# mLSTM numerators with tokens on partitions, layer norm by batch-norm statistics and transposes back, queries and keys in sixteen 32x32 parts of the array

**Profiler page.** The page is one execution under the profiler, slowest core; times in us unless marked ns, Lnnn a source line. Parts: engine busy times, 40 slices in busy tenths (PEclk is TensorE's granted clock), DMA queues, the critical chain, the costliest instruction groups (busy, mean ns, idle before and its releaser), DMA issues.

```text
span 1763.2 us, 16314 instructions
## 1 busy us (share of the span) xinstructions
PE 1593.7 (90%) x6293; PEld 974.8 (55%) x6293; DVE 601.1 (34%) x974; ACT 496.4 (28%) x944; POOL 167.2 (9%) x158
## 2 busy tenths in 40 slices
PE   4898998999999899967889999779799988999998
PEld 2454554666565544546555545455455546566655
DVE  1332005446530202366430144551533014645410
ACT  2301235334510114352211212550201343444300
POOL 1000001101100000043026000000100001111000
PEclk9899999999999999988999999899899999999999
DMA  6424232243413321254037222451222221212221
GB/s 195 143 96 163 101 116 96 96 151 136 143 48 96 124 96 48 96 190 169 0 121 185 102 80 77 150 195 48 60 96 96 95 96 49 96 72 72 96 85 47
DMA packets 96691, 185.97 MB, mean 105 GB/s; under 512 B 4880, under 2 KB 21680, under 8 KB 96624
## 3 DMA queue, kind: packets, MB, share of 16 engines
q1 hardware_dynamic: 87368, 158.40, 26.2%
q0 software_dynamic: 8640, 26.46, 4.7%
q10 hardware_dynamic: 616, 0.16, 0.1%
HBM read 164.47 MB, written 20.54 MB: 105 GB/s over the span
## 4 chain that ended last, share of the span: by engine, by line
PE 84%; DVE 8%; ACT 4%; issue 2%; DMA 2%; SPq 1%; DVEq 0%; ACTq 0%
PE acc L520 68%; PE mix L520 14%; DMA ring<-in_w_mod 1%; DVE dx L1640 1%; PE acc L585 1%; DVE hT L1571 1%; DVE rd L1553 1%; DVE fqk L1676 1%; PE mix L950 1%; DMA cst<-in_c_k_g 1%; DVE mix L1392 1%; ACT cp L1317 0%; DVE rstd L1687 0%; DVE gat L1655 0%; ACT cpt L1323 0%
## 5 line engine op out<-in xcount | busy, mean ns | idle before, releaser
L520 PE MATMUL acc<-hT,ring 128*128 128x385 f32 x1664 | 549.0, 492 | 15.8 <-DVE hT L1399 14.4
L520 PEld LDWEIGHTS acc<-hT,ring 128*128 128x128 f32 x1664 | 317.9, 192 | 244.7 <-issue 22.9
L520 PE MATMUL acc<-z,ring 128*128 128x385 f32 x512 | 166.8, 487 | 2.8 <-ACT rstd L1022 1.8
L520 PEld LDWEIGHTS acc<-z,ring 128*128 128x128 f32 x512 | 96.6, 189 | 73.0 <-issue 5.1
L520 PE MATMUL mix<-qs,ring 128*128 128x256 f32 x512 | 112.8, 381 | 7.8 <-DVE qs L1555 7.8
L520 PEld LDWEIGHTS mix<-qs,ring 128*128 128x128 f32 x512 | 96.8, 190 | 28.6 <-issue 15.7
L1411 DVE SCALAR_TENSOR_TENSOR y<-acc,modv,y 128x128 f32 x64 | 23.4, 413 | 216.3 <-PE acc L520 216.3
L520 PE MATMUL acc<-ring,hT 128*128 128x512 f32 x192 | 84.5, 602 | 0.0
L520 PE MATMUL acc<-xc,bd 128*128 128x385 f32 x128 | 53.6, 539 | 16.0 <-DVE hT L1571 8.4
L520 PEld LDWEIGHTS acc<-ring,hT 128*128 128x128 f32 x192 | 37.0, 194 | 47.4 <-issue 47.4
L1499 DVE SCALAR_TENSOR_TENSOR pm<-pm,fl 64x384 f32<-64x384 f32 x2 | 1.1, 551 | 179.0 <-ACT fl L1187 179.0
(11 more groups left out here) (297 smaller groups left out, 2037.6 us busy)
## 6 DMA issues: line engine op xcount, KB each, us to landing
ring<-in_w_mod SPq DMA_DIRECT2D x48, 1024.0 KB, 7.3
ring<-in_a_w_in SPq DMA_DIRECT2D x32, 1024.0 KB, 7.5
ring<-in_state_mlstm_C SPq DMA_DIRECT2D x16, 1024.0 KB, 7.7
out_new_C<-cst POOLq DMA_DIRECT2D x32, 512.0 KB, 3.2
ring<-in_a_w_out SPq DMA_DIRECT2D x16, 1024.0 KB, 7.8
ring<-in_c_w_in SPq DMA_DIRECT2D x16, 1024.0 KB, 7.2
ring<-in_b_w_in SPq DMA_DIRECT2D x12, 1024.0 KB, 6.5
ring<-in_b_w_out SPq DMA_DIRECT2D x4, 1024.0 KB, 6.5
```

What stands on the lines that cost most here:

```text
L520: return nc.tensor.matmul(out, lhsT=lhsT, rhs=rhs, start=start, stop=stop)
```

**Old kernel.**

| | us |
|---|---|
| median of 3 runs (1761.43 to 1765.12) | 1764.15 |
| profiled execution, its own time | 1764.88 |
| its span on the core | 1763.2 |
| PE busy | 1593.7 (90% of the span) |
| DVE busy | 601.1 (34%) |
| ACT busy | 496.4 (28%) |

**Computes.**

```python
q = headwise(xc, wq); k = headwise(xc, wk); v = headwise(xm, wv)   # 4x4 blocks on the diagonal
for d in (0, 1):                                                   # forward, backward
    s   = (q @ k.T) * exp(dmat - m_t)
    num = s @ v + w_inter * (q @ C0[d])                            # C0: 512 x 512 state, latent tokens only
    den = sum(s) + w_inter * (q @ n0[d])
    h_d = num / max(abs(den), exp(-m_t))
hsum = h_0 + h_1
hn   = layernorm(hsum over the 512 channels of the head) * out_g
y    = ((hn + skip * xc) * silu(z)) @ w_out
```

**Modification.** Four things change in the mLSTM layers.

- Queries and keys use only the 32x32 blocks on the diagonal of each 128x128 matrix. `queries_keys` makes sixteen matmuls with 32 rows and 32 columns, each in its own part of the array: rows 32k..32k+31 go to `mix` bank k, block g to partitions 32g. The channels of `aq` and `ak` therefore stand in another order, and C0 and n0 are loaded in that order: 8 DMAs for a chunk of C0 where there were 2, and 16 for n0 where there was 1. ACT copies two banks (770 columns) at once.
- Numerators have tokens on partitions: the stationary operand is a 128x128 block of `qs` or `pm`, the moving one 512 columns of C0 or `vtok`. Latent tokens go to `mix` banks 4 and 5, context tokens to an `acc` tile (`N_CTX`).
- The layer norm works along the free dimension: DVE's `bn_stats` and `bn_aggr` give mean and variance, ACT the square root of three numbers a partition, DVE the reciprocal and the normalised tile in SBUF (`hn3`). ACT preloads its tables for the square root and the exponential ahead of use.
- `head_turn` transposes back, three 128x128 transposes to an `acc` tile, four tiles a head, and DVE applies gain and skip as it moves each out.

```diff
-VECTORS = 15
+VECTORS = 30
-            phases += [("z", l, 4, 16), ("gate", l, 0, 3), ("pre", l, 0, 12), ("cols", l, 0, 1)]
+            phases += [("z", l, 4, 16), ("gate", l, 0, 3), ("pre", l, 0, 4), ("cols", l, 0, 1)]
-                phases += [(f"rest{h}", l, 0, 14 if h < AH - 1 else 2)]
-            phases += [("out", l, 4, 8)]
+                phases += [(f"rest{h}", l, 0, 9 if h < AH - 1 else 1)]
+            phases += [("turned", l, 0, 4), ("out", l, 4, 8)]
...
-        N_QN, N_ST, N_LATE, N_N, N_MEAN, N_Q, N_SQ, N_K = 0, 1, 5, 9, 10, 11, 15, 16
+        N_QN, N_ST, N_LATE, N_N, N_CTX, N_V, N_TURN, N_K = 0, 1, 5, 9, 10, 11, 14, 18
@@ SyncE: n0 and C0 @@
-            rows(sp, V_N0, i["state_mlstm_n"])
+            for g in range(G):
+                for k in range(HT):
+                    sp.dma_start(vrow[k:64:HT, seg(V_N0 + g * GR, GR)],
+                                 i["state_mlstm_n"].rearrange("a j d h (g k p) -> g k (a j d h) p", g=G, k=HT)[g, k]
+                                 ).then_inc(vec_in, 16)
...
+                        for d in range(2):
+                            for n in range(G):
+                                sp.dma_start(
+                                    ring[g % 2][seg(n * GR, GR), seg(d * 2048, 2048)].rearrange("p (k n) -> p k n", k=HT),
+                                    i["state_mlstm_C"][0, j, d, h].rearrange("(g k p) n -> g p k n", g=G, k=HT)[n]
+                                ).then_inc(ring_full[g % 2], 16)
@@ TensorE @@
+            def queries_keys(l, h, m):
+                if m == 0:
+                    pe.wait_ge(bd_ready, H + 1)
+                    if H:
+                        pe.wait_ge(p_ready, 2 * H)
+                        pe.wait_ge(a_ready, H)
+                else:
+                    pe.wait_ge(qk_moved, 4 * H + 2)
+                for k in range(HT):
+                    r = slice(GR * k, GR * k + GR)
+                    for g in range(G):
+                        ins = mm(mix[GR * g:GR * g + GR, seg(k * 512, W)], bd4[r, m, g, r], xc3[r, HT * h + g, :],
+                                 True, True)
+                ins.then_inc(qk_ready, 1)
@@ head(): before the broadcast @@
-                    pe.wait_ge(hs_moved, HT * H)
+                pe.wait_ge(qk_moved, 4 * H + 4)
+                if H:
+                    pe.wait_ge(num_moved, 2 * H)
@@ head(): numerators @@
-                            mm(out[e][:, LAT:W], c04[:, d, k, v[e]], qs3[d][:, k, :], d == 0 and k == 0, False)
+                            mm(out[t], qs3[d][:, k, (t - 1) * P:t * P], c04[:, d, k, :], d == 0 and k == 0, False)
+                for t in (1, 2):
+                    for s in (1, 2):
+                        ins = mm(out[t], pm[0][:, seg(s * 256 - P + (t - 1) * P, P)], vtok3[:, s, :], False, s == 2)
+                    ins.then_inc(num_ready, 1)
+                mm(bank(headtile(l, h, N_CTX)), pm[0][:, 0:P], vtok3[:, 0, :], True, True).then_inc(acc_ready, 1)
+            def head_turn(l, h):
+                pe.wait_ge(num_moved, 2 * H + 2)
+                moved(pe, headtile(l, h, N_CTX))
+                for e in range(HT):
+                    transposes(turntile(l, h, e), [
+                        (lambda ps, t=t: ps[:, seg(TOK[t], P)], hn3[:, t, e * P:(e + 1) * P]) for t in range(NT)])
@@ order on TensorE, in mlstm() @@
                     head(l, h)
-                    head_mean(l, h)
-                        qkv(l, h + 1, 0)
-                    head_square(l, h)
-                        qkv(l, h + 1, 1)
+                        queries_keys(l, h + 1, 0)
+                        values(l, h + 1)
+                    head_turn(l, h)
+                        queries_keys(l, h + 1, 1)
+                        context_keys(l, h + 1)
@@ ScalarE: copies of the numerators and the four squares go; in head() after the two exponentials @@
+                nc.scalar.preload_act_table(ACT.Sqrt)
+                nc.scalar.activation(hstd, mvar[:, 1::2], ACT.Sqrt, bias=eps[:, 0:1]).then_inc(std_ready, 1)
@@ order on ScalarE @@
                     head(l, h)
+                    head_norm(l, h)
+                        queries_keys(l, h + 1, 0)
+                        values(l, h + 1)
+                        nc.scalar.preload_act_table(ACT.Exp)
+                        queries_keys(l, h + 1, 1)
+                        context_keys(l, h + 1)
@@ VectorE, in place of subtract, reciprocal and multiply over 385 x 4 columns @@
+                for n, t in enumerate((1, 2, 0)):
+                    ins = nc.vector.bn_stats(stats3[:, t, :], src[t])
+                for t in range(NT):
+                    ins = nc.vector.bn_aggr(mvar[:, 2 * t:2 * t + 2], stats3[:, t, :])
+                dve.wait_ge(std_ready, H + 1)
+                link(nc.vector.reciprocal(hstd, hstd))
+                for t in range(NT):
+                    ins = nc.vector.tensor_scalar(hn3[:, t, :], src[t], mvar[:, 2 * t:2 * t + 1], hstd[:, t:t + 1],
+                                                  ALU.subtract, ALU.mult)
+                    ins.then_inc(num_moved if t else acc_moved[c % 2], 1)
+                for e in range(HT):
+                    stt(xc3[:, HT * h + e, :], acc[t % 2][:, 0:W], vec[:, v:v + 1], xc3[:, HT * h + e, :],
+                        ALU.mult, ALU.add).then_inc(acc_moved[t % 2], 1)
```

More of the change, by code:

```diff
@@ L121, with landed @@
 CHUNK0, TILE0, LAST_USE = plan()
+def landed():
+    transfers = [2] * len(LAST_USE)
+    for (name, _), g in CHUNK0.items():
+        if name[:3] == "c0_":
+            transfers[g] = 2 * G
+    return [16 * sum(transfers[g % 2:g + 1:2]) for g in range(len(transfers))]
+LANDED = landed()
 def trunk(nc, i, o):
@@ L383, in headtile, with turntile @@
                 return tile(f"ahead{h}", l, k - N_ST)
-            return tile(f"state{h}", l, k - N_LATE) if k < N_MEAN else tile(f"rest{h}", l, k - N_MEAN)
+            return tile(f"state{h}", l, k - N_LATE) if k < N_CTX else tile(f"rest{h}", l, k - N_CTX)
         def qkv_tiles(l, h):
             if h == 0:
[L389 to L393, removed]
+                return [tile("pre", l, n) for n in range(4)]
+            return [headtile(l, h - 1, n) for n in (N_V, N_V + 1, N_V + 2, N_K)]
+        def turntile(l, h, e):
+            return headtile(l, h, N_TURN + e) if h < AH - 1 else tile("turned", l, e)
         def rmstile(l, h):
@@ L541, in body @@
                         w3 = ring[slot][:, 0:k * cols_].rearrange("p (k n) -> p k n", k=k)
-                        pe.wait_ge(ring_full[slot], turn * 32 + 32 * ((g0 + s) // 2 + 1 + before))
+                        pe.wait_ge(ring_full[slot], turn * 32 + (LANDED[g0 + s] + 32 * before))
                         together = 2 if ready and not before and s == 0 else 0
@@ L1097, in norm, with queries_keys, values, context_keys @@
                                          scale=mod_col(1, k, 1), bias=mod_col(0, k, 1)).then_inc(h_lat, 1)
-            def qkv(l, h, part):
-                tiles = qkv_tiles(l, h)
-                if part != 1:
-                    for e in range(HT):
-                        move(tiles[e], aq3[:, e, :], lambda ps: ps[:, 0:W], scale=ADH ** -0.5)
-                if part != 0:
-                    for e in range(HT):
-                        move(tiles[4 + e], ak3[:, e, :], lambda ps: ps[:, 0:W])
-                    for e in range(NT):
-                        move(tiles[8 + e], vtok3[:, e, :])
-                    move(tiles[11], ktok[:, :])
+            def queries_keys(l, h, m):
+                act.wait_ge(qk_ready, 2 * (AH * A_BEFORE[l] + h) + m + 1)
+                for e in range(0, HT, 2):
+                    src = mix[:, seg(e * 512, 1024)].rearrange("p (e n) -> p e n", e=2)[:, :, 0:W]
+                    nc.scalar.activation((ak3 if m else aq3)[:, e:e + 2, :], src, ACT.Copy,
+                                         scale=1.0 if m else ADH ** -0.5).then_inc(qk_moved, 1)
+            def values(l, h):
+                for e in range(NT):
+                    move(qkv_tiles(l, h)[e], vtok3[:, e, :])
+            def context_keys(l, h):
+                move(qkv_tiles(l, h)[NT], ktok[:, :])
             def head(l, h):
```

141 lines of the change are left out of this document (52 added, 89 removed).

**Forecast.** PE's own work plus two short layer-norm waits were taken to bound the mLSTM head loop. From 1764.9 us: -44 transitions, -1 numerators, -6.6 head 0, +1 ends, +1 start, -49.6 in all; likeliest 1716 us, range 1703 to 1744.

**After the run.** Faster: a run takes 2.6% less time than it did.

The changed kernel takes 1717.05 us (median of 4 runs, 1714.41 to 1717.74); the kernel before, run beside it, 1762.79 us. The ratio is 0.9739, 95% interval 0.9718 to 0.9760: faster by 2.6%. The forecast was 1716 us (1703 to 1744), and the case that came is the one called "as forecast". That the total fits to 1 us is partly luck: the transitions gave 4 us more than forecast, the ends of the layers took 4 us more, and head 0 gave 2 us less once its scores are counted. The prediction's own sum, 1764.9 - 49.6, is 1715.3.

A forecast was written before the change was run, and what follows sets the result against it.

The forecast's parts named there:

- as forecast: Whole kernel: the summed terms hold, likeliest time 1716 us; chance 0.58.
- Transitions: Six head changes, last numerator pass to next scores: 11.3 us instead of 18.73, 7.4 each, 44 us gained.
- The four waits: PE idle in a transition before second value tile, second and fourth turn, and longest, about 0.9 us, before the broadcast.
- The rule on emptying PSUM: Twelve query or key sets in transitions: if each cost ACT's copies, not its passes, 6 us more, 1722.
- Numerators: Each head: 42 passes of 512 columns, 18.1 us against 18.24; 1 us gained in all.
- Head 0: Each mLSTM layer's first head, up to the transposes: 3.3 us gained, twice, 6.6 in all.
- After the last head: Last numerators to output projection: 0.9 us gained, 1.34 lost to slow PE after idling; 0.5 lost, twice, 1 us.
- Start: Kernel start: fifteen more DMAs ahead of the last small vector on SP's queue, 1 us lost.
- The clock in the transitions: Rival: PE's clock drops in the thinner transitions, 1.34 us each; point 1730 us, at most 1744; chance 0.22.
- Four at a time: Rival: only four array parts run together in queries and keys, about 3.0 us a set, 1733 us; chance 0.10.
- one behind another: Rival: the array parts of queries and keys run serially, 11.0 us a set, 1860 us; chance 0.06.
- the transition keeps its length: Rival: the DVE, ACT, PE chain takes twice the assumed hops, so PE waits instead; 1758 us; chance 0.04.

The follow-up runs named there:

- The doubled statistics: Changed kernel with the context tile's bn_stats made twice on DVE: 1726.42 us, ratio 0.9795.
- the keys in two steps: Changed kernel with ACT copying keys of mix banks 2 and 3 first; broadcast waits for that copy, scores for the other: 1716.24 us.
- The kernel of the norm alone: Changed kernel's numerators and norm, but queries and keys as full 128x128 blocks, C0 and n0 in natural order: 1729.26 us.
- the busy work: Changed kernel plus unread matmuls in PE's idle stretches: before head 0's scores 1708.75 us; in a separate run, after the last head, 1713.17 us.
- the last kernel: Changed kernel plus unread matmuls in both places, n0 in 4 DMAs, split key copies, earlier exponential table, no scores' wait for context keys: 1695.93 us.

**Why the prediction was right, and where it was off.**

- *Transitions*: forecast 7.4 us each, measured 18.73 - 10.68 = 8.05, six times 48 instead of 44. The largest single error is the price of a set, taken as 1.2 us from the broadcast's 0.95 plus 0.25 for more instructions; it is 0.86. That counts once, for the keys: the queries' 0.34 vanishes in the wait before value tile 1, which starts at 2.67 where 2.55 was forecast. Of the other 0.3, 0.2 is the third value tile, which does not wait for ACT as forecast (ACT's two copies take 1.50 us, not 1.72), and 0.15 the broadcast, 0.85 from start to start. The four waits stand where they were put, 0.20 to 0.67 us long; that is why the rest fits. The doubled statistics show that the norm's chain is on the path, and the keys in two steps that behind ACT's key copies its copy of the context keys is on it too.
- *The rule on emptying PSUM* (the Trainium skill, TensorEngine Tiling (Array Packing), PSUM Bottleneck) agrees in kind: the copies of a set (2 in 1.5 us) last longer than its passes (0.86), and the last wait of a transition is for them. But the prediction's own chain already held them, so no 6 us came on top.
- *Numerators*: 18.19 us (1453.87 to 1472.06) against a forecast of 18.1. Right, and worth next to nothing.
- *Head 0*: forecast 3.3 in each layer from the first set to the transposes; measured 17.73 to 14.40 in layer 0 and 17.85 to 15.22 in layer 3, so 3.3 and 2.6. But layer 0 then loses 1.6 to a slow broadcast and slow scores, which the kernel before did not have there; up to the end of the scores the gains are 1.7 and 2.7. The forecast took off 0.6 for slow passes, too little in layer 0. The kernel of the norm alone shows that the gain is not from the parts, and the busy work that ACT's path still waits for PE's slow sets in it.
- *After the last head*: forecast 0.5 lost each; measured 2.8 and 1.9 (from the end of the numerators to the projection's second part, 32.01 and 31.16 against 29.22). This term was mis-sized. The mechanism was named, PE slow after idling, but its price was taken from one scores block, 1.34 us; the slow clock reached through the turns (1.54 us for six against 0.88) and well into the projection, 22 to 23 us for 20.95. The forecast gain of 0.9 up to the projection's start did not come either: it starts 8.3 and 8.0 us after the numerators, and 7.5 with the busy work, against 7.76 before.
- *Start*: forecast +1; the first transposes are 2.6 late. The traces carry that to the `xm` projection; in the profiled pair slow passes of the kernel before hide it. The term was too small, and its miss doesn't show in the total. C0's 8 DMAs show no wait of PE.
- *The clock in the transitions*, the strongest rival at 0.22, did not come: 1.00 over a head period. *Four at a time* and *one behind another* are out at 0.86 us a set, and *the transition keeps its length* at 10.68.
- Between projection and next mLSTM layer some 1 us more passes in the changed kernel than head 0 and the ends account for; this was not traced to a cause.

**What to carry to other kernels.**

A pass that leaves the bounding engine gains only as much as it did not cover: price what it hid (the squares behind the queries) and the wait that comes next in the same queue. Where a change takes the work out from under a wait, as after the last head, count the clock that the idle engine loses afterwards, over all that follows and not over one block; a few passes that nobody reads can be cheaper than standing still. When a wait is split, look at what else the waiting instruction waits for, in the order of the engine that releases it.

**What was not expected of the hardware.**

- Thirty-two 32x32 passes of 385 columns in sixteen parts take 0.86 us, two and a half passes' time (0.345 each).
- A stand of 4.03 us cost 2 to 3 us of slower passes afterwards; the idle 3.92 and 2.89 us ahead of head 0's scores cost some 6 us in the two layers together.
- Stretches of the same program differ by 2 to 5 us from trace to trace in two places, at the first modulation rows and at the wait for modulation weights in layer 0's first head, each time with a lower granted clock. A gain of that size needs several traces, or a row in place. Whether filled idle stretches make a kernel repeat better is not shown: the five runs of the last kernel lie within 1.2 us, but the four of the norm alone, with nothing filled, within 0.8.
- SP's issue of a small DMA costs 0.63 to 0.64 us whether it moves 16 short runs or 64, so fewer, larger ones save SP's time, here 7.5 us.
